# Last expert pair of a two-layer MoE trunk: its output added through a weighted slot matrix on TensorE, not through memory

## The chip, the cores and the metric

The kernel runs on one core of a Trainium2 chip, as one launch. The metric is the time of the whole launch on the device in microseconds, as the median of several executions. The core has five engines with queues of their own: TensorE (PE), VectorE (DVE), ScalarE (ACT), GpSimd (POOL) and SyncE (SP), which here only issues DMAs. They meet through semaphores alone.

## The reference

A trunk of two layers works on 512 tokens of width 1024. In each layer there are two attention kinds behind one projection, then a mixture of 32 experts, of which every token uses two, then a gated embedding. Only the last two parts matter here.

```python
def hier_moe(x, w_rg, b_rg, w_re, b_re, w_gate, w_up, w_down):
    ...
    top_w = jax.nn.softmax(top_l, axis=-1) * gp
    expert_id = g * EXPERTS_PER_GROUP + top_i
    combine = jnp.sum(jax.nn.one_hot(expert_id, N_EXPERTS, dtype=jnp.float32) * top_w[..., None], axis=1)
    y = jnp.zeros_like(tf)
    for e in range(N_EXPERTS):
        hid = jax.nn.silu(t @ w_gate[e]) * (t @ w_up[e])
        y = y + combine[:, e:e + 1] * (hid @ w_down[e]).astype(jnp.float32)
    return y.astype(x.dtype).reshape(b, s, d)
...
        h = h + hier_moe(rmsnorm(h, g_moe[i]), w_rg[i], b_rg[i], w_re[i], b_re[i],
                         w_gate[i], w_up[i], w_down[i])

        gate = jax.nn.sigmoid((rmsnorm(h, g_ple[i]) @ w_pg[i]).astype(jnp.float32))
        h = h + (gate * (p[i] @ w_pe[i]).astype(jnp.float32)).astype(h.dtype)
```

## The kernel before

**Tiles.** The residual `h` stays in the core's memory as four tiles (`t` = 0 to 3) of 128 tokens by 1024. There is no scheduler: the order of every engine is the order in which its block is written, and each instruction waits for the semaphores named ahead of it.

**Expert pairs.** The experts run in 16 pairs (`pair`, on PE, ACT and DVE). An expert has 64 slots, so a pair fills 128 rows. POOL gathers the tokens of a pair from `x_rows` in memory (`gather`, L676). PE turns them, multiplies by the gate and up weights (L1866), turns the hidden rows (L1873) and multiplies by the down weights (L1883). ACT and DVE copy one half of the result each into `y_out` (L957, L1380), and POOL scatters its rows to `y_rows` in memory (L698), where each token has one row for its first and one for its second choice. The weights of a pair, 6.3 MB, go through a ring of three slots that SP refills. A token that finds no free slot goes into an overflow loop that every engine asks for after pair 15: it loads two values from `xtra_i` into registers and branches around the loop if there is nothing to do. With these inputs there is nothing to do.

**Back into the residual.** When pair 15 is scattered and the overflow is over (`x_over`, POOL L723), SP reads `y_rows` back, 1 MB for each tile (L533, three buffers `back`). DVE multiplies both rows by the token's two weights `top_w` and adds them to `h` (`combine`, L1483 and L1486), which releases `h_moe`.

**The gate stage.** For each tile ACT takes the mean square (L759), POOL its root (L599, L601), DVE scales the tile (`scaled`, L1100), PE turns it (`turn_tile`, L1565), ACT rounds it into `x_hi` (L972), DVE takes the rest into `x_lo` (`ple_split`, L1428), and PE multiplies by `w_pg`: eight units `k`, a tile and a half of the columns each, of 24 matmuls (L1952). The matrix `w_pg` is split likewise in 16 pieces: ACT makes `g_hi` (`gate_high`, L965), DVE `g_lo` (`gate_low`, L1420). Unit `k` wants the sigmoid of unit `k-2` (`gate`, L1003) off its bank; `embed` (L1494, L1496) adds the result to `h`. In the first layer the next layer's norm is woven in: `mean_square(3, t)`, `scaled_by`, and PE's `mix_turn` (L1572) between units.

Of the kernel before, what the change touches and what calls it, by code (L numbers as in the profile page):

```python
# [24 lines left out]
def _program(nc, io, out):  # L25
# [8 lines left out]
    P = 128  # L34
# [119 lines left out]
    gate_s = [cut(O_SB + b * HALF, HALF) for b in range(2)]  # L154
# [10 lines left out]
    g_lo = rounded("g_lo", LATENT, DC, D)  # L165
    v_lo = rounded("v_lo", ARENA, DC, SBW)
# [21 lines left out]
    sel_x = cut(XT + 2 * D, 2 * NT, SLOT)  # L188
# [138 lines left out]
    y_stored = [Signal(f"y_stored{b}", 16 * PAIRS // 2) for b in range(2)]  # L327
    y_free = Signal("y_free", PAIRS, 1)

    x_sel, x_row, x_idx, x_w, x_in = [nc.alloc_semaphore(n) for n in ("x_sel", "x_row", "x_idx", "x_w", "x_in")]  # L330
    x_T, x_silu, x_hid, x_hT, x_y, x_store = [nc.alloc_semaphore(n) for n in ("x_T", "x_silu", "x_hid", "x_hT", "x_y", "x_store")]
# [3 lines left out]
    x_over = Signal("x_over", 1)  # L335
    back_in = [Signal(f"back_in{t}", 16) for t in range(NT)]
# [12 lines left out]
    def alone(eng):  # L349


        eng.sem_inc(passed, 1)
# [52 lines left out]
    with nc.Block() as block:  # L405
# [3 lines left out]
        def _(sp):  # L409
# [32 lines left out]
            for L in range(DEPTH):  # L442

                sp.dma_start(w_r[:, :, 0:NG], io["w_rg"].rearrange("l (p c) n -> l p c n", c=DC)[L]).then_inc(r_in.sem, 16)
                sp.dma_start(w_r[:, :, NG:NR], io["w_re"].rearrange("l (p c) n -> l p c n", c=DC)[L]).then_inc(r_in.sem, 16)
                sp.wait_ge(v_done.sem, v_done.at(L, NT))
# [58 lines left out]
                pg_v = io["w_pg"].rearrange("l (p c) n -> l p c n", c=DC)  # L505
                for k in range(2):
                    cols = slice(k * HALF, (k + 1) * HALF)
                    sp.dma_start(w_g[:, :, cols], pg_v[L][:, :, cols]).then_inc(w_g_in[k].sem, 16)
                sp.wait_ge(dn_done.sem, dn_done.at(L, PAIRS))
# [5 lines left out]
                with sp.If(n_xtra > 0):  # L515
                    with sp.Fori(0, XTRA) as j:
                        with sp.If(j < n_xtra):
                            sp.wait_ge(x_idx, so_far + j + 1)
                            alone(sp)
                            e = sp.value_load(xtra_i[0:1, bass.ds(j + 2, 1)], min_val=0, max_val=NE - 1)  # L520
                            one = w_pair[0][:, 0]
# [3 lines left out]
                        sp.nop()  # L525
                sp.nop()

                sp.wait_ge(x_over.sem, x_over.at(L, 1))
                for t in range(NT):
                    if t == NT - 1:  # L530
                        sp.dma_start(emb[:, 0], emb_v[0]).then_inc(emb_in[0].sem, 16)
                        sp.wait_ge(h_moe.sem, h_moe.at(L, 1))
                    sp.dma_start(back[t % 3], y_rows.rearrange("(a t p) d -> t p a d", a=2, p=P)[t]).then_inc(back_in[t].sem, 16)  # L533

                for t in range(1, NT):
                    sp.dma_start(emb[:, t], emb_v[t]).then_inc(emb_in[t].sem, 16)
                if L + 1 < DEPTH:
                    load_v(L + 1)
# [12 lines left out]
        def _(pool):  # L551
# [25 lines left out]
            pool.memset(xtra_f[:], 0.0).then_inc(made, 1)  # L577
            pool.iota(expert_no[:], [[1, NE]], base=0, channel_multiplier=0,
# [12 lines left out]
            pool.wait_ge(made, 21 + ROPE // 2)  # L591
# [12 lines left out]
            for L in range(DEPTH):  # L604
# [81 lines left out]

                def stored_rows(n):
# [4 lines left out]
                for n in range(PAIRS):  # L692
# [9 lines left out]
                stored_rows(PAIRS - 1)  # L702
# [5 lines left out]
                with pool.If(n_xtra > 0):  # L708
                    with pool.Fori(0, XTRA) as j:
                        with pool.If(j < n_xtra):  # L710
                            pool.wait_ge(x_idx, so_far + j + 1)
# [4 lines left out]
                            pool.wait_ge(x_y, so_far + j + 1)  # L716
# [7 lines left out]
                pool.sem_inc(x_over.sem, 1)  # L724

                for t in range(2 * NT, 3 * NT):
                    root(rstd[:, t:t + 1], ms[:, t:t + 1], squared, squared.at(L, t + 1), rooted)
                if L + 1 < DEPTH:
# [94 lines left out]

# [1164 lines left out]
```

## Time and profile before

| | us |
|---|---|
| median of 3 runs | 1343.86 (1342.4 to 1344.16) |
| the profiled execution | 1348.19 |
| its span, first to last instruction | 1346.2 |
| PE busy (share of the span) | 1135.2 (84%) |
| DVE busy | 508.8 (38%) |
| ACT busy | 375.3 (28%) |
| POOL busy | 207.6 (15%) |

The shares are means over stages with different limits, so the stage is read from its own rows: the chain of waits says what ended last at each step, and the timeline of an engine says when it worked and what it waited for. All times in the rows are microseconds from the span's start. "issue" in a chain is time in which an engine waited for nothing that the profile shows, and an engine's name with a q behind it is that engine's instruction queue.

### The profile page before, as it was taken

To read this page: it belongs to the slowest core of one execution; us is meant where nothing else is said; L and a number is where in the kernel's file an instruction comes from. 1 tells how busy PE (TensorE), PEld (TensorE's weight loads), DVE (VectorE), ACT (ScalarE), POOL (GpSimd) and SP (SyncE) were. 2 spreads that over 40 slices of the span, in tenths; PEclk is the share of its full clock that TensorE was granted. 3 is DMA by queue.
4 is the path that set the end of the run, shared out by engine and by line. 5 is a ranking of instruction groups with operands and counts; after the bars stand their busy time and mean duration, and the time that the engine had idled before them with its cause. 6 is when DMAs were issued, how large, how long until landed. Compare 5 with 4: busy or idle time off the path is not lost.

```text
span 1346.2 us, 14614 instructions
## 1 busy us (share of the span) xinstructions
PE 1135.2 (84%) x5620; PEld 668.2 (50%) x5620; DVE 508.8 (38%) x1013; ACT 375.3 (28%) x809; POOL 207.6 (15%) x273
## 2 busy tenths in 40 slices
PE   6999888999699887764999989799988988878386
PEld 5887555555333222313878865465543333322165
DVE  6335635433522111126543553473343121111453
ACT  5235545401111101124332454461020111111322
POOL 4004420101111111001120242201011111000001
PEclk9999998999799989996999998999998998889688
DMA  8210004222999999976041100135069999999702
GB/s 256 83 67 1 1 1 172 114 105 100 360 419 419 420 422 420 419 296 250 1 152 60 67 1 1 39 134 204 31 261 373 418 420 420 422 420 409 295 10 78
DMA packets 70189, 287.49 MB, mean 214 GB/s; under 512 B 17264, under 2 KB 18288, under 8 KB 46320
## 3 DMA queue, kind: packets, MB, share of 16 engines
q1 hardware_dynamic: 60912, 269.87, 50.0%
q0 software_dynamic: 9216, 16.80, 3.3%
q8 instruction: 40, 0.66, 0.2%
q14 instruction: 21, 0.17, 0.0%
HBM read 276.15 MB, written 27.26 MB: 225 GB/s over the span
## 4 chain that ended last, share of the span: by engine, by line
PE 58%; DMA 20%; DVE 11%; ACT 6%; SPq 3%; issue 2%; POOL 0%; POOLq 0%; DVEq 0%; ACTq 0%
PE bank L1866 10%; DMA low<-in_w_up 9%; PE bank L1790 8%; DMA high<-in_w_up 8%; PE bank L1618 6%; PE bank L1952 5%; PE bank L1594 4%; PE bank L1631 3%; PE bank L1883 3%; PE bank L1582 3%; PE bank L1642 3%; PE bank L1712 2%; PE bank L1704 2%; PE bank L1825 2%; ACT high L913 2%
## 5 line engine op out<-in xcount | busy, mean ns | idle before, releaser
L1373 DVE TENSOR_TENSOR high<-high,bank 128x256 f32<-128x256 f32 x32 | 19.3, 604 | 265.5 <-ACT high L952 265.5
L1790 PE MATMUL bank<-low,high 128*128 128x512 f32 x256 | 113.2, 595 | 0.0
L1866 PE MATMUL bank<-low,high 128*64 128x512 f32 x384 | 91.1, 629 | 12.8 <-DMA low<-in_w_up 12.8
L1883 PE MATMUL bank<-low,high 128*64 128x512 f32 x352 | 80.4, 598 | 12.0 <-ACT high L954 12.0
L1866 PE MATMUL bank<-low 128*64 128x512 f32 x320 | 76.3, 631 | 16.2 <-DMA low<-in_w_up 16.2
L952 ACT ACTIVATE high<-bank 128x256 f32<-128x256 f32 x32 | 12.3, 383 | 272.9 <-PE bank L1866 272.9
L649 POOL TENSOR_TENSOR low<-low 128x128 f32<-128x128 f32 (+3 forms) x64 | 65.5, 1043 | 137.7 <-DVE low L1200 137.7
L1790 PEld LDWEIGHTS bank<-low,high 128*128 128x128 f32 x256 | 47.4, 190 | 53.9 <-issue 53.9
L676 POOL DMA_INDIRECT low<-x_rows,tok_i x32 | 32.8, 1026 | 238.0 <-PE bank L1852 204.7
L698 POOL DMA_INDIRECT y_rows<-high,row_i x32 | 32.4, 1012 | 223.5 <-DVE high L1380 223.5
L1866 PEld LDWEIGHTS bank<-low,high 128*64 128x64 f32 x384 | 30.8, 145 | 71.5 <-issue 69.3
L1380 DVE COPY high<-bank 128x512 f32<-128x512 f32 x32 | 22.1, 692 | 115.6 <-PE bank L1883 115.6
L1952 PE MATMUL bank<-g_hi,x_hi 128*128 128x512 f32 x128 | 54.3, 424 | 12.2 <-DVE x_lo L1428 12.2
L759 ACT ACTIVATE junk<-low 128x1024 bf16<-128x1024 f32 x24 | 25.3, 1056 | 133.6 <-DVE low L1270 89.5
L1866 PE MATMUL bank<-high,low 128*64 128x512 f32 x192 | 48.8, 666 | 14.0 <-DMA high<-in_w_up 14.0
L790 ACT ACTIVATE w_hi<-low 128x512 fp32r<-128x512 f32 (+1 forms) x64 | 35.3, 558 | 83.9 <-PE bank L1618 62.2
L1866 PEld LDWEIGHTS bank<-low 128*64 128x64 f32 x320 | 24.9, 146 | 66.5 <-issue 53.6
L1565 PE MATMUL bank<-ident,high 128*128 128x128 f32 x128 | 18.4, 292 | 41.7 <-DVE high L1100 41.7
L957 ACT ACTIVATE high<-bank 128x512 f32<-128x512 f32 x32 | 19.1, 597 | 122.3 <-PE bank L1883 122.3
L1952 PE MATMUL bank<-g_lo,x_hi 128*128 128x512 f32 x128 | 52.7, 411 | 0.0
L1952 PE MATMUL bank<-g_hi,x_lo 128*128 128x512 f32 x128 | 52.6, 411 | 0.0
L1852 PE MATMUL bank<-ident,low 128*128 128x128 f32 x256 | 38.4, 298 | 16.3 <-DMA low<-x_rows,tok_i 13.3
(260 smaller groups left out, 2254.9 us busy)
## 6 DMA issues: line engine op xcount, KB each, us to landing
low<-in_w_down SPq DMA_DIRECT2D x22, 2048.0 KB, 31.0
low<-in_w_gate SPq DMA_DIRECT2D x20, 2048.0 KB, 28.4
low<-in_w_up SPq DMA_DIRECT2D x20, 2048.0 KB, 32.9
high<-in_w_gate SPq DMA_DIRECT2D x10, 2048.0 KB, 28.4
high<-in_w_up SPq DMA_DIRECT2D x10, 2048.0 KB, 34.8
high<-in_w_down SPq DMA_DIRECT2D x10, 2048.0 KB, 35.4
low<-in_w_in SPq DMA_DIRECT2D x6, 2048.0 KB, 13.8
low<-in_w_out SPq DMA_DIRECT2D x2, 4096.0 KB, 12.7
```

Source lines behind the costliest of these rows:

```text
L649: pool.tensor_tensor(take[:, u % 2, s, S - n:S], take[:, u % 2, s, S - n:S], stay[:, u % 2, s, S - n + 1:S + 1], ALU.mult).then_inc(sb_w.s ...
L790: act.activation(unit_high(k), unit_weights(k), ACT.Copy).then_inc(hi_ready.sem, 1)
L1582: last = pe.matmul(ps(t), x[:, c, t * P:(t + 1) * P], w[:, c], start=(c == 0 and j == 0), stop=(c == DC - 1 and j == 2))
L1594: last = pe.matmul(ps(t, n), x[:, c, t * P:(t + 1) * P], w, start=(first and j == 0), stop=(final and j == 2))
L1618: last = pe.matmul(ps(4 + m % 4), w[:, c], x[:, 4 * ch + c], start=(ch == 0 and c == 0 and i == 0), stop=(ch == 1 and c == 3 and i == 2))
L1631: pe.matmul(ps(banks + s, n), q(m, s, qb), k(m, s, n), start=True, stop=False)
L1642: last = pe.matmul(ps(to, P, off=qb * P, lo=HD * s, hi=HD * (s + 1)), v[:, kb, hd * HD:(hd + 1) * HD], w[:, u % 2, s, kb * P:(kb + 1) * P] ...
L1790: last = pe.matmul(ps(2 * (k % 2) + kind), oT[kind][:, m, t * P:(t + 1) * P], w_o[:, c, half * HALF:(half + 1) * HALF], start=(m == 0), st ...
L1852: last = pe.transpose(ps(c // 4, P, off=(c % 4) * P), tok_x[b][:, c * P:(c + 1) * P], ident[:])
L1866: last = pe.matmul(ps(2 + b, lo=SLOT * e, hi=SLOT * (e + 1)), xgT[b][:, c, SLOT * e:SLOT * (e + 1)], w_gu[2 * slot + e][:, :, c], start=(c ...
L1883: last = pe.matmul(ps(6 + half, lo=SLOT * e, hi=SLOT * (e + 1)), hidT[b][:, j, SLOT * e:SLOT * (e + 1)], w_dn[2 * slot + e][:, j, half * H ...
L1952: last = pe.matmul(ps(6 + k % 2), x[:, c, t * P:(t + 1) * P], w[:, c, cols], start=(c == 0 and j == 0), stop=(c == DC - 1 and j == 2))
```

## The change

Pair 15 is no longer scattered to memory. Ahead of the pairs POOL builds `last_sel`, for each tile a 128 by 128 matrix that has a token's weight where the token holds a slot of pair 15, and `back_w`, the two weights with the same tokens set to zero. Between pairs 14 and 15 every engine asks for the overflow, PE turns the four matrices into bank 4, and ACT copies them out (`last_T`). When pair 15's `y_out` is there, PE multiplies it with `last_T` into two banks for each tile (`last_rows`), and DVE adds these to `h` (`from_banks`). The other rows are read back from `y_rows` once pair 14 is scattered and added with `back_w` (`from_memory`). As rows of pair 15 are never written now, `y_rows` is filled with zeros once, by eight DMAs at the start of the first layer.

The right half of `w_pg` is loaded behind two of the read-backs instead of with the left half. The banks that `turn_tile` uses are 0 and 1 for all tiles, and the next layer's first weights (`load_v`) wait for the whole residual. Line numbers of the changed kernel are some 60 to 90 higher at the same code.

```diff
-    back = [cut(XT - 2 * (3 - b) * D, 2, D) for b in range(3)]
+    back = [cut(at, 2, D) for at in (LATENT + DC * D, ARENA, ARENA + 2 * D, ARENA)]
...
         def _(sp):
...
+                if L == 0:
+                    sp.wait_ge(const_ready.sem, 1)
+                    for k in range(2 * NT):
+                        sp.dma_start(y_rows[k * P:(k + 1) * P], zeros).then_inc(y_zeroed, 16)
...
+                load_gates(0)
                 sp.wait_ge(x_over.sem, x_over.at(L, 1))
-                for t in range(NT):
-                    if t == NT - 1:
-                        sp.dma_start(emb[:, 0], emb_v[0]).then_inc(emb_in[0].sem, 16)
-                        sp.wait_ge(h_moe.sem, h_moe.at(L, 1))
-                    sp.dma_start(back[t % 3], y_rows.rearrange("(a t p) d -> t p a d", a=2, p=P)[t]).then_inc(back_in[t].sem, 16)
+                for b in range(2):
+                    sp.wait_ge(y_stored[b].sem, y_stored[b].at(L, 16 * (PAIRS // 2 - b)))
+                load_back(0)
+                load_back(1)
+                load_gates(1)
+                load_back(2)
+                sp.wait_ge(dn_done.sem, dn_done.at(L, PAIRS))
+                sp.dma_start(emb[:, 0], emb_v[0]).then_inc(emb_in[0].sem, 16)
+                sp.wait_ge(h_moe.sem, h_moe.at(L, 2))
+                load_back(3)
...
         def _(pool):
...
+                pool.tensor_tensor(last_prod.rearrange("p a k s -> p (a k) s"), sel_rank.rearrange("p k (e s) -> p (k e) s", e=2),
+                                   last_c.rearrange("p k e -> p (k e)").unsqueeze(2).to_broadcast([P, 4 * NT, SLOT]), ALU.mult
+                                   ).then_inc(step.add(L), 1)
...
+                pool.wait_ge(slots_ready.sem, slots_ready.at(L, 1))
+                alone(pool)
+                pool.tensor_tensor(last_sel.rearrange("p t (e s) -> p (t e) s", e=2), last_prod[:, 0], last_prod[:, 1],
+                                   ALU.add).then_inc(last_ready.sem, 1)
...
         def _(act):
...
+                act.wait_ge(last_ready.sem, last_ready.at(L, 1))
...
+                act.activation(last_T, ps(4).rearrange("p (a b) -> p a b", a=NT), ACT.Copy).then_inc(last_turned.sem, 1)
+                pair(PAIRS - 1, 1)
+                for c in range(5):
+                    gate_high(0, c)
+                mean_square(2, 0, h_moe, 1)
+                for c in range(5, DC):
+                    gate_high(0, c)
+                ple_high(0)
+                mean_square(2, 1, h_moe, 2)
                 for c in range(DC):
                     gate_high(1, c)
-                mean_square(2, 0, h_moe, 1)
-                mean_square(2, 1, h_moe, 2)
-                ple_high(0)
                 mean_square(2, 2, h_moe, 3)
-                mean_square(2, 3, h_moe, 4)
...
                     gate(0)
                     ple_high(1)
+                    mean_square(2, 3, h_moe, 4)
                     gate(1)
...
         def _(dve):
...
+                def from_memory(t):
+                    dve.wait_ge(back_in[t].sem, back_in[t].at(L, 16))
+                    for a in range(2):
+                        dve.scalar_tensor_tensor(h[:, t], back[t][:, a], back_w[:, a, t:t + 1], h[:, t], ALU.mult,
+                                                 ALU.add).then_inc(step.add(L), 1)
+                        step.wait(L)
+                def from_banks(t):
+                    dve.wait_ge(last_done.sem, last_done.at(L, t + 1))
+                    dve.tensor_tensor(h[:, t], h[:, t], ps2(2 * (t % 3) if t < 3 else 2, D), ALU.add).then_inc(h_moe.sem, 1)
...
         def _(pe):
...
+                for t in range(NT):
+                    last = pe.transpose(ps(4, P, off=t * P), last_sel[:, t], ident[:])
+                last.then_inc(last_flip.sem, 1)
+                pair(PAIRS - 1, (PAIRS - 1) // RING, (PAIRS - 1) % 6, False, True)
+                pe.wait_ge(y_act.sem, y_act.at(L, PAIRS))
+                pe.wait_ge(y_dve.sem, y_dve.at(L, PAIRS))
+                pe.wait_ge(last_turned.sem, last_turned.at(L, 1))
+                def last_rows(t, b):
+                    for half in range(2):
+                        last = pe.matmul(ps(b + half), last_T[:, t], y_out[1][:, half * HALF:(half + 1) * HALF], start=True, stop=True)
+                    last.then_inc(last_done.sem, 1)
+                for t in range(NT - 1):
+                    last_rows(t, 2 * t)
```

DVE after the pairs, first layer. Before, L1420 is `gate_low`, L1483 and L1486 `combine`, L1100 `scaled`, L1428 `ple_split`; eight more `gate_low` stand ahead of the overflow question, and so ahead of the first row:

```order
L1420 SCALAR_TENSOR_TENSOR g_lo<-high,g_norm,g_hi 128x512 x2
L1483 SCALAR_TENSOR_TENSOR low<-low,top_w 128x1024
L1486 SCALAR_TENSOR_TENSOR low<-low,top_w 128x1024
L1420 SCALAR_TENSOR_TENSOR g_lo<-high,g_norm,g_hi 128x512 x3
L1100 TENSOR_SCALAR high<-low,rstd 128x128x8
```

Now, with L1552 `from_memory`, L1559 `from_banks`, L1488 `gate_low`, L1165 `scaled` and L1496 `ple_split`, from pair 15's copy on:

```order
L1445 COPY high<-bank 128x512
L1552 SCALAR_TENSOR_TENSOR low<-high,low 128x1024 x2
L1559 TENSOR_TENSOR low<-low,bank 128x1024
L1488 SCALAR_TENSOR_TENSOR g_lo<-high,g_norm,g_hi 128x512 x5
L1165 TENSOR_SCALAR high<-low,rstd 128x128x8
L1488 SCALAR_TENSOR_TENSOR g_lo<-high,g_norm,g_hi 128x512 x3
L1496 TENSOR_TENSOR x_lo<-bank,x_hi 128x4x128 x2
L1552 SCALAR_TENSOR_TENSOR low<-high,low 128x1024 x2
L1559 TENSOR_TENSOR low<-low,bank 128x1024
L1488 SCALAR_TENSOR_TENSOR g_lo<-high,g_norm,g_hi 128x512 x2
L1165 TENSOR_SCALAR high<-low,rstd 128x128x8
L1488 SCALAR_TENSOR_TENSOR g_lo<-high,g_norm,g_hi 128x512 x6
```

All 16 `gate_low` now stand behind pair 15's copy and among the adds of the first two tiles, and each tile has one more add.

PE around pairs 14 and 15, first layer. Before, L1883 is the down matmul, L1866 gate and up, L1873 the turn of the hidden rows, L1907 to L1909 the overflow question; the first two rows are pair 14's:

```order
L1873 MATMUL bank<-ident,high 128x128 x2
L1883 MATMUL bank<-low,high 64x512 x8
L1866 MATMUL bank<-low 64x512 x16
L1873 MATMUL bank<-ident,high 128x128 x2
L1883 MATMUL bank<-low,high 64x512 x8
L1907 TENSOR_LOAD xtra_i
```

Now, with L1961 the down matmul of pair 14 and L1982 to L1984 the overflow question:

```order
L1951 MATMUL bank<-ident,high 128x128 x2
L1961 MATMUL bank<-low,high 64x512 x8
L1982 TENSOR_LOAD xtra_i
L1982 ISA x2
L1983 TENSOR_LOAD xtra_i
L1983 ISA x2
L1984 COMPARE_AND_BRANCH
```

and behind the loop, with L2021 the turn of `last_sel`, L1944 to L1961 pair 15, L2031 `last_rows` and L1643 `turn_tile`:

```order
L1984 UNCONDITIONAL_BRANCH
L2021 MATMUL bank<-ident,high 128x128 x4
L1944 MATMUL bank<-low 64x512 x16
L1951 MATMUL bank<-ident,high 128x128 x2
L1961 MATMUL bank<-low,high 64x512 x8
L2031 MATMUL bank<-high 128x512 x6
L1643 MATMUL bank<-ident,high 128x128 x8
```

The question and four turns stand between pair 14's last and pair 15's first matmul, and six matmuls are new between pair 15 and the gate stage.

## Rows read from the trace of the kernel before

**Rows 1.** Chain of waits, first layer: start us, us, what.
```profile
596.11 0.70 DVE high L1380
...
597.65 6.13 DMA y_rows<-high,row_i
...
605.56 4.78 DMA low<-y_rows
...
611.69 1.29 DVE low L1486
...
628.30 1.16 ACT junk L759 x2
...
630.55 1.41 DVE high L1100
...
639.34 7.37 PE bank L1952 x24
...
647.58 5.46 PE bank L1952 x24
```
**Rows 2.** Chain of waits, second layer, the same places.
```profile
1255.09 0.70 DVE high L1380
...
1297.84 7.38 PE bank L1952 x24
```
**Rows 3.** Timeline of DVE, first layer: start, us, operation, [idle before <-releaser].
```profile
598.30 5.39 DVE L1420 SCALAR_TENSOR_TENSOR g_lo<-high,g_norm,g_hi 128x512 fp32r<-128x512 f32 x8 [1.50 <-ACT g_hi L965]
...
621.35 1.29 DVE L1428 TENSOR_TENSOR x_lo<-bank,x_hi 128x512 fp32r<-128x512 f32 x2 [1.90 <-ACT x_hi L972]
...
641.75 0.69 DVE L1494 TENSOR_TENSOR high<-high,low 128x512 f32<-128x512 f32 x1
```
**Rows 4.** Timeline of ACT, first layer.
```profile
597.54 5.01 ACT L965 ACTIVATE g_hi<-high,g_norm 128x512 fp32r<-128x512 f32 x8 [0.84 <-DMA high<-in_w_pg]
...
635.59 1.28 ACT L1003 ACT_TABLE_LOAD   x1
...
637.38 1.08 ACT L972 ACTIVATE x_hi<-bank 128x512 fp32r<-128x512 f32 x2
```
**Rows 5.** Timeline of PE, first layer: pair 14's down matmuls, the gate stage's first turn.
```profile
579.69 3.65 PE L1883 MATMUL bank<-low,high 128*64 128x512 f32 x16 [0.47 <-ACT high L954]
...
617.11 1.97 PE L1565 MATMUL bank<-ident,high 128*128 128x128 f32 x8 [21.05 <-DVE high L1100]
```
**Rows 6.** Queues of PE and ACT at the overflow question: ns min/median/max, first to last start.
```profile
L1907 PEldq TENSOR_LOAD <-xtra_i x2: 305/396/488, 596.9 to 1255.9; - x2
...
L1909 PEldq COMPARE_BRANCH  x2: 212/218/223, 598.6 to 1257.2; - x2
...
L980 ACTq TENSOR_LOAD <-xtra_i x2: 281/282/282, 598.4 to 1256.1; - x2
```
**Rows 7.** Timeline of POOL, first layer: the scatter of pair 14.
```profile
584.92 0.98 POOL L698 DMA_INDIRECT y_rows<-high,row_i  x1 [13.44 <-DVE high L1380]
```
**Rows 8.** DMA issues from 583 to 586 us: the same scatter, last number us to landing.
```profile
y_rows<-high,row_i POOLq DMA_INDIRECT x1, 7.5
```
**Rows 9.** POOL by shape: busy us, mean ns of one, idle before.
```profile
L649 POOL TENSOR_TENSOR low<-low 128x512 f32<-128x512 f32 x16 | 25.8, 1630 | 35.1 <-DVE low L1200 35.1
...
L612 POOL TENSOR_TENSOR x_lo<-low,x_hi 128x1024 fp32r<-128x1024 f32 x6 | 15.6, 2606 | 21.1 <-ACT x_hi L773 21.1
```
**Rows 10.** Timelines of DVE and ACT, second layer: last slot number, pair 0's first silu.
```profile
1025.74 0.17 DVE L1407 TENSOR_SCALAR slot_f<-slot_f 128x8 f32<-128x8 f32 x1
...
1025.80 0.38 ACT L952 ACTIVATE high<-bank 128x256 f32<-128x256 f32 x1 [17.54 <-PE bank L1866]
```
**Rows 11.** Busy times by stretch: last three numbers PE's granted clock, DMA share, GB/s.
```profile
600.00:605.00 5.00, 0.00 (x0) 0.00 (x0) 3.69 (x6) 2.55 (x5) 0.00 (x0) 0.50 0.09 36
1025.00:1030.00 5.00, 4.21 (x24) 1.98 (x22) 2.67 (x7) 0.77 (x2) 0.99 (x1) 1.00 1.02 421
```
**Rows 12.** DMA queues of the page: the packets that bring instructions.
```profile
q8 instruction: 40, 0.66, 0.2%
```

More of the change, by code:

```diff
@@ L165, in _program @@
     g_lo = rounded("g_lo", LATENT, DC, D)
+    gate_s = [cut(V_HI + DC * SBW + b * HALF, HALF) for b in range(2)]
     v_lo = rounded("v_lo", ARENA, DC, SBW)
@@ L187, in _program @@
     sel_tok = cut(R1 + 768, 2 * NT, NE)
-    sel_x = cut(XT + 2 * D, 2 * NT, SLOT)
+    sel_x = cut(XN + 3 * DE, 2 * NT, SLOT)
+    last_prod = cut(Y_AT + D, 2, 2 * NT, SLOT)
+    last_sel = cut(XN + 6 * DE, NT, P)
+    last_c = cut(R1 + 144, 2 * NT, 2)
+    last_T = cut(Y_AT + 2 * D, NT, P)
+    back_w = cut(Y_AT + 3 * D, 2, NT)
+    kept = cut(Y_AT + 3 * D + 2 * NT, 2, NT)
+    zeros = cut(LATENT, D)
+    FREE = 1
     steps7 = cut(ARENA + 2 * EXPERT, NE, 7)
@@ L335, in _program @@
     x_over = Signal("x_over", 1)
+    last_ready, last_flip, last_turned, last_done = [Signal(f"last_{n}", m) for n, m in (("ready", 1), ("flip", 1), ("turned", 1), ("done", NT))]
+    y_zeroed = nc.alloc_semaphore("y_zeroed")
     back_in = [Signal(f"back_in{t}", 16) for t in range(NT)]
@@ L577, in _ @@
             pool.memset(xtra_f[:], 0.0).then_inc(made, 1)
+            pool.memset(zeros, 0.0).then_inc(made, 1)
             pool.iota(expert_no[:], [[1, NE]], base=0, channel_multiplier=0,
@@ L691, in _ @@
                 to_row = dict(bounds_check=2 * S - 1, oob_is_err=False)
-                for n in range(PAIRS):
+                for n in range(PAIRS - 1):
                     if n + 4 < PAIRS:
@@ L972, in ple_high @@
                         act.activation(x_hi[:, 4 * g:4 * g + 4, t * P:(t + 1) * P],
-                                       ps(2 * (t % 2) + g).rearrange("p (a b) -> p a b", a=4), ACT.Copy).then_inc(ple_hi.sem, 1)
-                for c in range(DC):
-                    gate_high(0, c)
+                                       ps(g).rearrange("p (a b) -> p a b", a=4), ACT.Copy).then_inc(ple_hi.sem, 1)
                 act.wait_ge(slots_ready.sem, slots_ready.at(L, 1))
@@ L1409, in _ @@
                 alone(dve)
+                dve.wait_ge(last_ready.sem, last_ready.at(L, 1))
+                alone(dve)
                 with dve.Fori(0, PAIRS // 6) as i:
@@ L1413, in _ @@
                         pair(6 * i + r, r, True)
-                for n in range(PAIRS // 6 * 6, PAIRS):
+                for n in range(PAIRS // 6 * 6, PAIRS - 1):
                     pair(n, n % 6, n + 2 < PAIRS)
@@ L1427, in ple_split @@
                         at = (slice(None), slice(4 * g, 4 * g + 4), slice(t * P, (t + 1) * P))
-                        dve.tensor_tensor(x_lo[at], ps(2 * (t % 2) + g).rearrange("p (a b) -> p a b", a=4), x_hi[at].bitcast(fp32),
+                        dve.tensor_tensor(x_lo[at], ps(g).rearrange("p (a b) -> p a b", a=4), x_hi[at].bitcast(fp32),
                                           ALU.subtract).then_inc(ple_lo.sem, 1)
-                for c in range(DC):
-                    gate_low(0, c)
-                dve.wait_ge(y_free.sem, y_free.at(L, PAIRS + 1))
                 alone(dve)
@@ L1898, in _ @@
                         pair(6 * i + r, 2 * i + r // RING, r, True)
-                for n in range(PAIRS // 6 * 6, PAIRS):
-                    pair(n, n // RING, n % 6, n + 2 < PAIRS, n == PAIRS - 1)
-                pe.wait_ge(y_act.sem, y_act.at(L, PAIRS))
-                pe.wait_ge(y_dve.sem, y_dve.at(L, PAIRS))
+                for n in range(PAIRS // 6 * 6, PAIRS - 1):
+                    pair(n, n // RING, n % 6, n + 2 < PAIRS)
                 pe.wait_ge(slots_ready.sem, slots_ready.at(L, 1))
@@ L1939, in _ @@
                 pe.nop()
+                pe.wait_ge(last_ready.sem, last_ready.at(L, 1))
+                for t in range(NT):
[11 more added lines that the diff above has]
+                    last_rows(t, 2 * t)
                 turn_tile(2, 0, 0)
```

174 lines of the change are left out of this document (103 added, 71 removed).

## The prediction

> **What bounds the kernel now.** I read the chain of waits first, around the end of the pairs in both layers. In the first layer it runs from DVE's copy of pair 15 (ends at 596.8) into the scatter of that pair (6.1 us), the read-back (4.8 us), DVE's adds (the first tile is whole at 613.0) and through a long exchange of small steps among ACT, POOL, DVE and PE to the third gate unit, k = 2, at 639.3 [rows 1]. From there on the chain lies on PE, unit after unit. So the stretch to read is from the copy's end, which I call T0, to the start of k = 2: 639.3 - 596.8 = 42.5 us in the first layer and 1297.8 - 1255.8 = 42.0 us in the second [rows 1, 2]. Then the engines' timelines: while the scatter and the read-back run, ACT and DVE have the splitting of w_pg to do, 8 pieces in 5.0 us on ACT and 8 in 5.4 us on DVE for each half [rows 3, 4], so half of what fills the wait is work that has to be done anyway. PE stands still for 21 us and its granted clock is at 0.50, the lower level of 1.2 GHz [rows 5, 11].
>
> **What is removed and what takes its place.** Gone from the path are the scatter of pair 15, the overflow question behind it, the read-back and one of the two reasons to wait for memory. The splitting loses its cover: 16 pieces of 0.63 us on ACT and of 0.67 us on DVE now stand between the adds. So I don't subtract the wait; I lay the new order out from T0, with the durations of before.
>
> The units are: an add of one read-back row, 1.3 us, two for a tile, 2.6 [rows 1]; a piece of g_lo 0.67 [rows 3] and of g_hi 0.63 [rows 4]; a mean square 1.16, then POOL's root up to DVE's start, 630.55 - 629.46 = 1.1; scaling 1.3 to 1.4, I take 1.3 [rows 1]; the turn of a tile 2.0 on a cold PE [rows 5], which I halve to 1.0 on a warm one; x_hi 0.6 for its first half, then x_lo 1.3 for both [rows 3, 4]; the table load and one sigmoid on ACT 637.4 - 635.6 = 1.8 [rows 4]; a gate unit 7.4 after a gap and 5.5 without one [rows 1]. One unit is not in the trace: an add of 1024 columns out of two banks. x_lo reads two times 512 columns out of banks in 1.3 us [rows 3]; a copy of 512 columns costs 0.7 [rows 1]. I take 1.25 and keep 1.2 to 1.4.
>
> First tile: memory adds to T0 + 2.6, bank add to 3.85, mean square to 5.0, root to 6.1. DVE does five pieces of g_lo meanwhile, to 7.2, and so scales late, to 8.5 (before it started on the root). Turn to 10.5, x_hi to 11.1, x_lo to 12.4: the first gate unit starts at T0 + 12.4, and k = 0 ends at 19.8.
>
> Second tile: DVE's adds run from 12.4 to 16.3. Only then ACT takes the mean square, to 17.5, and only behind that the right half of g_hi, which stands after it in its order, so DVE's two pieces of g_lo end at 19.4 and the scaling at 20.7. PE turns the tile to 21.7 and does k = 1 to 27.2; the six pieces of g_lo that are left end at 24.7, ahead of what PE needs.
>
> Third tile: adds from 24.7 to 28.5, mean square to 29.7, table load and sigmoid to 31.5, x_hi of the second tile to 32.1, x_lo to 33.4. k = 2 starts at T0 + 33.4. It is the DVE and ACT chain that ends last there; PE has been done for 6 us. Against 42.5 and 42.0 that is **9.1 us and 8.6 us** less.
>
> **What is given back.**
>
> First, PE's sequence between pairs 14 and 15. The question costs 596.9 to 598.8 = 1.9 us in the first layer and 1.5 us in the second when PE has nothing else to do [rows 6]. Its ends are nothing and 1.9 us: nothing, if PE's queue goes on to it while the 16 down matmuls of pair 14 (3.65 us, [rows 5]) still run. ACT did just that: its value load ran at 598.4, inside its eight pieces from 597.5 to 602.6 [rows 4, 6]. No row shows it for PE. I take nothing for the question, nearest to ACT's row; the other end is a rival below. The four turns can't hide: the eight of a tile take some 1.0 us warm, so 0.5 us a layer. By "Advanced Engine Details and Errata" of the Trainium skill (Sequencer Loop), engine instructions are pushed into a queue and further ones are read while a control instruction runs. By that the question would be free here as well.
>
> Second, the read-back of tile 0 now waits for the scatter of pair 14, which is issued at 584.9 and lands 7.5 us later, at 592.4 [rows 7, 8]. A read-back landed 4.8 us after its issue on an idle queue [rows 1]: 597.2, against T0 = 597.3 with the turns. But the queue isn't quite idle: the left half of w_pg was still awaited at 597.5 [rows 4], then with the right half among it, which now comes later. From nothing to 3 us a layer; I take 1.0.
>
> Third, only in the first layer: DVE does the fourth tile's adds after x_lo of the second, where they were done before it. From k = 2's start (X): scaling of the third tile to X + 1.3, adds to 5.2, mean square to 6.3, root to 7.4, scaling to 8.7. Two embed units of two operations of 0.7 each [rows 3] end at 10.1 and 11.5. ACT's sigmoid of k = 2 waits for the first, 10.7; x_hi 11.8; the next layer's first mean square 13.0, root 14.1, scaling 15.4. PE reaches mix_turn behind k = 3 at 7.4 + 1.0 + 5.5 = 13.9, so it waits 1.5 us there. In the second layer there is no mix_turn, and x_lo of the third tile is ready at 13.1, in time.
>
> **What is hidden.** POOL's eight added operations ahead of the pairs hold back ACT and DVE (last_ready). The large ones are 1024 columns, 2.6 us, and 512 columns, 1.3 to 1.6 us [rows 9]; the first comes while DVE still works on the slots, the second behind the last slot number. In the second layer that ends at 1025.9, and pair 0's silu started at 1025.8 [rows 10], so pair 0 is up to 1.8 us late. Its cover is the weight stream: from there the DMAs are 1.02 busy at 421 GB/s [rows 11], and the pairs behind wait for weights anyway. Without that cover it would cost 0.5 to 1.8 us a layer. The eight DMAs of zeros (4 MB, some 10 us at that rate) stand behind the first weights on SP, ahead of a wait for the first projection; POOL's memset of the zeros (under 1 us) stands ahead of the constants. Nothing of either is on the path; I keep 0 to 1 us. The right half of w_pg is wanted from T0 + 17.5 on and the read-backs of tiles 1 to 3 from 12.4, 24.7 and X + 1.3 on; at 2.4 us for 1 MB they are there. load_v waits for the fourth tile at X + 5.2 and has 2 MB, 5 us, to bring until the v pieces behind k = 4.
>
> **The sum.** First layer: 9.1 - 0.5 - 1.0 - 1.5 = 6.1. Second: 8.6 - 0.5 - 1.0 = 7.1. Together 13.2 us off the profiled execution's 1348.2 us (span 1346.2): 1335.0. The median of the runs is 4.3 us lower than that execution, and the same 13 us off 1343.9 give **1331 us**. Its own ends: no wait for tile 0, no wait at mix_turn, 16.7 off, 1327; both waits full (3 us a layer), 1 us for the zeros, 8 off, 1336.
>
> **The rivals.**
>
> PE's queue does wait for its matmuls. Then the question costs 1.5 to 1.9 us in each layer, ahead of pair 15, with nothing to cover it; for it speaks that no row shows PE loading a value while matmuls run, against it ACT's row. 13.2 - 3.4 = 9.8 off: 1334 us.
>
> The clock stays low longer. PE now stands still for some 6 us ahead of k = 2, where the gap was 2.6 us, and k = 2 took 7.4 us instead of 5.5 after that gap [rows 1]. If all of its 24 matmuls ran at the lower level, it would take 10.9: 3.5 us more in each layer, 1338 us. Against it: k = 0 came after 21 us of standstill and a turn, and took no longer than k = 2. By "TensorE: Matmul & The Clock Gate" of the Trainium skill (Why this matters for your kernels), a gap between bursts of matmuls puts the array back to the lower clock; by that the change pays here for standing still, and the price is this rival's.
>
> It doesn't do what it says: the read-back takes the place of the scatter. If tile 0's rows land behind the remaining w_pg and not beside it, at some 11 us after their issue (the 7.5 us of a scatter in a full queue and half as much again), DVE waits 6 us a layer: 10 us of the 13 are gone, 1341 us.
>
> Slower than before: PE's branch around the overflow loop now falls where the DMAs are full. Instructions come by DMA too [rows 12]. If the code behind the loop isn't in the core, PE waits for a fetch; a small DMA in that full queue takes 7.5 us [rows 8]. The fetch has 1.7 us of cover, what is left of pair 14's 3.65 us after the question. Two fetches one after the other, 15 us less 1.7, in each layer would give 1331 + 26 = 1357 us; it turns slower from 8.3 us of fetch a layer on, as 6.6 us a layer is what there is to lose. For it: in before PE branched with an idle queue and had 20 us of nothing behind it. Against it: PE jumps back in its pair loop under the same load, and there the chain shows only weights.
>
> **How the numbers follow.** Forecast 0.60 (1331), PE's queue waits 0.14 (1334), clock 0.10 (1338), read-back 0.06 (1341), fetch 0.06 (1357), none of these 0.04, half of it within 0.2%. A difference under 0.2% (2.7 us) can't be told from none. Faster 0.60 + 0.14 + 0.10 + 0.05 = 0.89 (of the read-back, 0.01 goes to no change); same 0.03, with 0.02 of the rest; slower 0.08. The range takes in the forecast's own ends, PE's queue and nearly all of the clock: 1326 to 1338.
>
> **What would show it.** In the profile after: no scatter behind the last pair's copy; the first gate matmul 12 to 14 us after that copy and k = 2 some 33 to 36; pair 14's last down matmul and pair 15's first gate matmul 0.5 us apart (2.4 if PE's queue waits, over 8 if a fetch does); DVE's first add of read-back rows within 1 us of the copy's end, released by DVE itself or by the DMA; PE waiting 1 to 2 us at mix_turn in the first layer alone; the first gate units at the same mix of clock levels as before. A first gate matmul later than T0 + 20 would make it wrong, and so would a later end of pair 15.

## The result

The changed kernel takes **1339.53 us** in the median of nine runs (1336.30 to 1342.29), the kernel before 1344.16 (1341.02 to 1346.57) beside it. The ratio is 0.9956, with a 95% interval of 0.9944 to 0.9969: 4.2 to 7.5 us off (0.31% to 0.56% of 1344.16). The two medians alone differ by 4.6 us. Faster, as forecast, but above the upper end of the forecast's range (1338).

The page and two stretches of the profiled execution after (1336.30 us, span 1334.5):

```profile
span 1334.5 us, 14726 instructions
PE 1156.3 (87%) x5660; PEld 676.9 (51%) x5660; DVE 521.0 (39%) x1021; ACT 374.3 (28%) x809; POOL 217.2 (16%) x288
```

The chain of waits from pair 15's copy on, first layer (start us, us, what). It answers to [rows 1]:

```profile
596.80 0.69 DVE high L1445
597.50 1.21 DVE low L1552
...
600.05 1.22 DVE low L1559
601.27 3.31 DVE g_lo L1488 x5
604.58 1.22 DVE high L1165
...
607.66 1.23 DVE x_lo L1496 x2
608.90 1.20 DVE low L1552
...
629.94 8.17 PE bank L2047 x24
638.11 0.87 PE bank L1643 x8
```

No scatter and no read-back of rows stands behind pair 15's copy on the chain any more. DVE goes on without a wait, and k = 2 starts at 629.94 - 597.50 = 32.4 us behind T0, where it was 42.5. In the second layer it is 32.5 (1285.36 against a copy that ends at 1252.89). So this one execution shows more than was forecast for the stage. It is the fastest of its nine, and the one profiled before was above the range of its runs, so the difference of these two (11.9 us) says little. Two things in it pointed at the loss. Pair 0 starts late. ACT's timeline there:

```profile
368.34 1.28 ACT L1005 ACT_TABLE_LOAD   x1 [22.39 <-POOL high L732]
369.63 0.38 ACT L1005 ACTIVATE high<-bank 128x256 f32<-128x256 f32 x1
```

And PE's timeline at pair 0's turn and down matmuls, at pair 14's gate and up matmuls, and at the seam of pairs 14 and 15:

```profile
370.71 0.69 PE L1951 MATMUL bank<-ident,high 128*128 128x128 f32 x2 [4.75 <-DVE high L1438]
372.07 5.47 PE L1961 MATMUL bank<-low,high 128*64 128x512 f32 x16 [0.67 <-ACT high L1007]
...
567.74 10.05 PE L1944 MATMUL bank<-low,high 128*64 128x512 f32 x32 [3.28 <-DMA low<-in_w_up]
...
579.81 3.65 PE L1961 MATMUL bank<-low,high 128*64 128x512 f32 x16 [0.47 <-ACT high L1007]
583.40 0.66 PE L2021 MATMUL bank<-ident,high 128*128 128x128 f32 x4
583.99 7.09 PE L1944 MATMUL bank<-low 128*64 128x512 f32 x32
```

The table load of silu, which stood at 348.39 before, now waits with ACT for last_ready. PE stands still for 4.75 us and does pair 0's down matmuls in 5.47 us, where pair 14 takes 3.65. Pair 14's gate and up matmuls (x32 in the row) take 10.05 us, where pair 15's take 7.09. PE's granted clock was at 0.50, the lower level of 1.2 GHz, for the first of them, and 0.70 over all (the last three numbers are granted clock, DMA share and GB/s); over pair 15's it was 1.00:

```profile
567.74:577.80 10.06, 10.05 (x32) 3.16 (x32) 0.00 (x0) 0.00 (x0) 0.00 (x0) 0.70 1.03 416
```

Below, a pair 14 is called cold where it takes 8 us or more for these matmuls, and warm where it takes 7.1.

### The profile page after: what moved, and what is told of

It is laid out like the page before. It is cut to its first block, busy times and chain, and to the rows that moved or that the text cites. A ratio compares the mean times of both kernels' runs of the same rounds, so it can differ in the third digit from the quotient of the medians.

```text
span 1334.5 us, 14726 instructions
## 1 busy us (share of the span) xinstructions
PE 1156.3 (87%) x5660; PEld 676.9 (51%) x5660; DVE 521.0 (39%) x1021; ACT 374.3 (28%) x809; POOL 217.2 (16%) x288
## 4 chain that ended last, share of the span: by engine, by line
PE 61%; DMA 15%; DVE 13%; ACT 6%; SPq 2%; issue 2%; POOL 0%; DVEq 0%; POOLq 0%; ACTq 0%
DMA low<-in_w_up 11%; PE bank L1944 11%; PE bank L1868 8%; PE bank L1696 7%; PE bank L2047 5%; PE bank L1961 5%; PE bank L1672 4%; PE bank L1709 3%; PE bank L1660 3%; DMA high<-in_w_up 3%; PE bank L1720 3%; PE bank L1790 2%; PE bank L1782 2%; PE bank L1903 2%; DVE g_lo L1488 2%
## 5 line engine op out<-in xcount | busy, mean ns | idle before, releaser
L1944 PE MATMUL bank<-low,high 128*64 128x512 f32 x384 | 98.9, 674 | 21.1 <-DMA low<-in_w_up 21.1
L1961 PE MATMUL bank<-low,high 128*64 128x512 f32 x352 | 84.6, 624 | 12.0 <-ACT high L1007 12.0
L1944 PE MATMUL bank<-low 128*64 128x512 f32 x320 | 72.2, 604 | 9.4 <-DMA low<-in_w_up 9.4
L1944 PEld LDWEIGHTS bank<-low,high 128*64 128x64 f32 x384 | 33.0, 155 | 85.2 <-issue 85.2
L1961 PEld LDWEIGHTS bank<-low,high 128*64 128x64 f32 x352 | 25.9, 143 | 56.9 <-issue 46.9
L1944 PEld LDWEIGHTS bank<-low 128*64 128x64 f32 x320 | 24.1, 139 | 55.3 <-issue 47.1
L1265 DVE TENSOR_TENSOR_SCAN low<-low,ones 128x128 f32<-128x128 f32 (+3 forms) x64 | 49.2, 811 | 6.7 <-ACT low L907 6.6
L1930 PEld LDWEIGHTS bank<-ident,low 128*128 128x128 f32 x256 | 30.3, 151 | 39.1 <-issue 39.1
```

The costliest lines, as they stand in the source:

```text
L1265: dve.tensor_tensor_scan(run, run, ones[:, 0:1].to_broadcast([P, n]), 1.0, ALU.mult, ALU.mult).then_inc(sb_scan.sem, 1)
L1944: last = pe.matmul(ps(2 + b, lo=SLOT * e, hi=SLOT * (e + 1)), xgT[b][:, c, SLOT * e:SLOT * (e + 1)], w_gu[2 * slot + e][:, :, c], start=(c ...
L1961: last = pe.matmul(ps(6 + half, lo=SLOT * e, hi=SLOT * (e + 1)), hidT[b][:, j, SLOT * e:SLOT * (e + 1)], w_dn[2 * slot + e][:, j, half * H ...
```

## The experiments

A stands for "the late pair 0 is what is lost", B for "the weight stream hides it", C for "it shifts the pairs' clock". D, E and F came up on the way. Times are medians of runs beside the kernel before on the same chip, and ratios are the recorded ones; three of the kernels are the changed one again, as a mark on each chip.

| kernel | us | ratio to before | 95% interval |
|---|---|---|---|
| e1 late wait | 1337.39 | 0.9943 | 0.9925 to 0.9961 |
| e2 before, with POOL's operations and the wait | 1344.28 | 0.9996 | 0.9982 to 1.0011 |
| e3 before again | 1344.38 | 0.9995 | 0.9980 to 1.0011 |
| e4 changed again (chip of e1 to e3) | 1337.67 | 0.9951 | 0.9932 to 0.9970 |
| e5 read-back alone | 1337.22 | 0.9934 | 0.9915 to 0.9952 |
| e6 late wait, read-back alone | 1333.75 | 0.9914 | 0.9895 to 0.9933 |
| e7 right half of w_pg first | 1348.49 | 1.0025 | 1.0011 to 1.0039 |
| e8 changed again (chip of e5 to e7) | 1335.27 | 0.9926 | 0.9910 to 0.9942 |
| f1 left half of w_pg split | **1331.67** | **0.9898** | 0.9878 to 0.9918 |
| f2 split, late wait | 1332.14 | 0.9898 | 0.9875 to 0.9921 |
| f3 changed again (chip of f1, f2) | 1336.94 | 0.9939 | 0.9918 to 0.9960 |

### e1 and e2: the wait ahead of pair 0

e1 moves it, on ACT and on DVE alike:

```diff
-                act.wait_ge(last_ready.sem, last_ready.at(L, 1))
-                alone(act)
                 with act.Fori(0, PAIRS // 2 - 1) as i:
...
                     act.wait_ge(y_free.sem, y_free.at(L, n))
+                    act.wait_ge(last_ready.sem, last_ready.at(L, 1))
                     act.activation(y_out[b][:, HALF:D], ps(7), ACT.Copy).then_inc(y_act.sem, 1)
```

> The changed kernel with one thing moved: ACT and DVE wait for last_ready at their first copy into y_out, not ahead of the pair loop. Theory A (the missing 8 us of the forecast are lost ahead of pair 0: the wait holds back silu, the ACT table load stands behind it, PE stands still 4 to 5 us and goes cold, and the weight stream doesn't absorb it): pair 0's silu starts within 1 us of the end of its gate and up matmuls, PE's gap there falls under 2 us, and the time falls by 5 to 8 us against the changed kernel, to 1332 to 1335. Theory B (the weight stream absorbs the late pair 0, as forecast; what is missing is that the gate stages of a median run save less, or that the execution profiled before was a slow one): the gap goes all the same, the time stays within 1.5 us of the changed kernel, 1338 to 1341. Theory C (the late pair 0 shifts which pairs wait long for weights, so that pair 14 runs at the low clock): pair 14's gate and up matmuls fall from 10 to 7 to 8.5 us and the time by 2 to 5 us, 1335 to 1338.

e2 adds POOL's block and both waits to the kernel before:

```diff
+                act.wait_ge(last_ready.sem, last_ready.at(L, 1))
+                alone(act)
                 with act.Fori(0, PAIRS // 2) as i:
```

> The kernel before with POOL's eight added operations and the two waits for last_ready ahead of the pair loop, and nothing else of the change (last_sel and back_w are made and not used). Theory A: slower than before by 5 to 8 us, 1349 to 1352. Theory B: within 1.5 us of before. Theory C: slower by 2 to 5 us, with a colder pair 14.

e1 did to pair 0 what it should. ACT's timeline in e1:

```profile
347.93 1.28 ACT L1005 ACT_TABLE_LOAD   x1
366.92 0.39 ACT L1005 ACTIVATE high<-bank 128x256 f32<-128x256 f32 x1 [17.71 <-PE bank L1942]
```

The table load is back at its early place, and PE's gap there is 2.01 us in place of 4.75 (the down matmuls behind it still take 5.10). The time stayed: 0.9943 against 0.9951 for the changed kernel on that chip (e4). In e2 pair 0 was as late as in the changed kernel. PE's timeline in e2:

```profile
372.23 0.54 PE L1903 MATMUL bank<-ident,high 128*128 128x128 f32 x2 [3.77 <-DVE high L1401]
373.45 6.52 PE L1913 MATMUL bank<-low,high 128*64 128x512 f32 x16 [0.67 <-ACT high L982]
```

That cost nothing: 0.9996. Theory A falls by both. C falls too: in e1's profile pair 14 took 7.1 and 8.4 us, as C expected, and the time stayed; in e2's it took 9.8 and 10.1 at no cost. The weight stream does hide the late pair 0. What then is lost shows in the marks.

### e3, e4, e8, f3: the two kernels again

No edit.

> The kernel before once more, for a second profile. Theory B: its stretch from the end of the first layer's attention to the copy of pair 15 differs from the first profile's by 2 us or more, as much as that of the changed kernel does. Theories A and C: it agrees within 1.5 us a layer, and pair 14 takes 7 to 8.5 us again. The time: within 0.2% of before by either.

> The changed kernel once more, for a second profile and as the mark for the others on this chip: 0.9956 of before, 1338 to 1341. Theories A and C: pair 0's turn comes 4 to 5 us after its last gate and up matmul again. C: pair 14 takes 10 us again in both layers. B: the stages' lengths differ from the first profile by 2 us or more.

> The changed kernel as the mark on this chip, and a third profile of it. Both theories: 0.9950 to 0.9956 of before, 1337 to 1340. D: in each layer either pair 14's gate and up matmuls take 10 us and the first gate matmul starts 11.5 us after pair 15's copy, or they take 7 us and it starts 14 to 15 us after it.

> The changed kernel as the mark on this chip: 0.9926 to 0.9956 of before. In a layer where pair 14's gate and up matmuls take about 7 us, DVE waits 2 to 3 us for tile 0's rows and the first gate matmul starts 14 to 15.5 us behind pair 15's copy; where they take about 10 us, no wait and 11.5 us.

e3 agreed with the first profile of the kernel before, against what B expected of it: from the ranking matmuls (ahead of the pairs; they give each token its place within its expert) to the end of pair 15's copy 256.4 and 256.5 us in its layers, against 256.3 and 256.9. The changed kernel does not agree with itself. In e4's first layer and both layers of e8 and f3 pair 14 was warm, and DVE waited behind pair 15's copy. The chain of waits in f3, first layer:

```profile
580.04 0.70 DVE high L1445
...
581.57 7.60 DMA y_rows<-high,row_i
589.17 0.02 SPq L552
...
589.23 7.52 DMA high<-y_rows
...
596.78 1.29 DVE low L1552
...
605.24 1.98 PE bank L1643 x8
```

The chain doesn't run over pair 15 at all. It comes from the copy of pair 14, over its scatter and the read-back of tile 0, to DVE at 596.78, though pair 15's copy ended at 594.0. Per layer, from the timelines (us):

| | pair 14's gate and up matmuls | DVE's wait for tile 0's rows | first gate matmul behind pair 15's copy |
|---|---|---|---|
| first profile, both layers | 10.1, 10.0 | 0, 0 | 11.5, 11.5 |
| e4 | 7.1, 10.0 | 2.79, 0 | 15.2, 11.5 |
| e8 | 7.1, 7.1 | 2.81, 2.63 | 15.3, 15.1 |
| f3 | 7.1, 7.1 | 2.76, 2.54 | 15.2, 15.0 |

Either pair 14 is cold and ends up to 3 us later, or DVE waits nearly 3 us and PE, standing still for 5.73 us instead of 2.87, then turns the tile in 1.97 us instead of 1.09 (granted clock 0.50 and 1.00). PE's turn of tile 0, in the first profile and in f3:

```profile
605.85 1.09 PE L1643 MATMUL bank<-ident,high 128*128 128x128 f32 x8 [2.87 <-DVE high L1165]
```

```profile
605.24 1.97 PE L1643 MATMUL bank<-ident,high 128*128 128x128 f32 x8 [5.73 <-DVE high L1165]
```

Counted from the ranking matmuls, the gate stage begins at nearly the same time in both cases: its first matmul comes 271.2 to 272.8 us behind them in the four first layers and 271.7 to 273.6 in the second ones. The first profile happened to have a cold pair 14 in both layers. e1 had the wait as well, 2.73 us in its first layer and 1.28 in its second. Its early pair 0 doesn't show at pair 15's copy any more: that ends 256.7 and 256.9 us behind the ranking matmuls, and 256.7 to 258.6 in the warm layers of the marks.

What pair 14's clock goes with can be read off all traces. Where PE had waited 1.7 us or less for weights ahead of pair 14, it was warm, in 12 layers of 12. Where it had waited 3.3 us, it was cold in 11 of 14. What makes the wait the one or the other, no run shows.

### e5, e6, e7: what the read-back stands behind

Theory D put the wait down to the transfers around the read-back, E to the clock alone. e5:

```diff
                 load_back(0)
+                sp.wait_ge(back_in[0].sem, back_in[0].at(L, 16))
                 load_back(1)
                 load_gates(1)
```

> The changed kernel; SP issues the read-back of tile 0, waits until it has landed, and only then issues the read-back of tile 1, the right half of w_pg and the rest. Theory A has fallen (moving the wait for last_ready gave nothing, adding it to the kernel before cost nothing). Theory D: what ends last at pair 15's end is the DMA stream; tile 0's 1 MB shares the DMA engines with the 4 MB issued right behind it, lands 5.4 to 7.6 us after its issue, and where pair 14 ran warm DVE waits some 3 us for it. D expects a landing 3 to 5 us after the issue, no wait of DVE behind pair 15's copy, the first gate matmul 11.5 us behind it in both layers, and 2 to 5 us less than the changed kernel run beside it. Theory E (the missing part is the clock of pair 14 and the attention stages, which changes from run to run): the landing comes earlier all the same, the time stays within 1.5 us.

> Both edits: ACT and DVE wait for last_ready at their first copy into y_out, and SP waits for tile 0's read-back ahead of the rest. Theory D: the late wait gave nothing because the earlier end of pair 15 only met the read-back; with both, the end of pair 15 comes 256 to 257 us after the ranking matmuls in each layer, as in the kernel before, and the first gate matmul 11.5 us behind it: 5 to 8 us less than the changed kernel, 1330 to 1333. Theory E: within 1.5 us of the run with SP's wait alone.

e7:

```diff
+                load_gates(1)
                 load_back(0)
                 load_back(1)
-                load_gates(1)
                 load_back(2)
```

> The changed kernel with the right half of w_pg (2 MB) issued ahead of the read-back of tile 0 and not behind the one of tile 1: a dose of what theory D holds for the cause. D: tile 0 lands 2 to 4 us later, DVE waits 3 to 6 us in each layer, and the time rises by 3 to 8 us against the changed kernel. E, and my forecast's hidden read-back: within 1.5 us of it.

e5 missed what D expected. In its first layer, where pair 14 was warm, DVE waited 2.68 us as before, with a read-back of 7.4 us, and its median is not below the mark's (0.9934 against 0.9926). The 4 MB behind the read-back don't hold it up. e6 stands at 0.9914 against that mark, and the intervals overlap; one of its layers had a cold pair 14 (9.8 us) and no wait, the other (8.5 us) waited 1.17 us. It decides nothing. e7 gave the dose, larger than expected (3 to 6 us of wait, 3 to 8 in time). DVE's timeline in e7, first and second layer:

```profile
604.02 2.61 DVE L1552 SCALAR_TENSOR_TENSOR low<-high,low 128x1024 f32<-128x1024 f32 x2 [8.59 <-DMA high<-y_rows]
...
1266.22 2.60 DVE L1552 SCALAR_TENSOR_TENSOR low<-high,low 128x1024 f32<-128x1024 f32 x2 [8.32 <-DMA high<-y_rows]
```

Some 5.8 us more wait in each layer than in f3, and a kernel slower than before: 13 us above the mark. E falls by this, since pair 14 was warm in both layers, as in f3. What stands ahead in SP's queue counts, not what stands behind. The DMA issues (last number: us to landing) say it directly. In the first layer of f3, where the left half of w_pg was issued at 567.92 and the read-back at 589.23:

```profile
high<-in_w_pg SPq DMA_DIRECT2D x1, 2048.0 KB, 26.3
...
high<-y_rows SPq DMA_DIRECT2D x1, 1024.0 KB, 7.5
```

The left half lands at 594.2 and the read-back 2.6 us behind it, at 596.8. In the first profile the same two were issued at 566.18 and 591.79:

```profile
high<-in_w_pg SPq DMA_DIRECT2D x1, 2048.0 KB, 28.5
...
high<-y_rows SPq DMA_DIRECT2D x1, 1024.0 KB, 5.4
```

Landing at 594.7 and 597.2, 2.5 us behind, and T0 was 597.5. In e7 the right half, issued at 590.65, took 10.8 us to 601.4 and the read-back came at 604.0, 2.6 us behind. By "DMA: Bandwidth & Descriptors" of the Trainium skill (Queues, rings and completion order), the transfers of one issuing engine are consumed in ring order on each DMA engine. By that each DMA engine takes up its part of tile 0's rows only behind its part of what was issued before, and these three traces agree.

The queue ahead is not a full stream, though. In f3, just before and after the read-back was issued (last three numbers as above):

```profile
588.00:590.00 2.00, 0.81 (x4) 0.40 (x6) 0.60 (x1) 0.41 (x2) 0.00 (x0) 1.00 0.36 138
590.00:592.00 2.00, 2.00 (x12) 0.71 (x10) 0.00 (x0) 0.00 (x0) 0.00 (x0) 1.00 0.90 292
```

The DMA engines were busy for 0.36 of the time, and the left half still landed only at 594.2. So the mean load doesn't tell when the transfer ahead is done; that some engines were late with their parts fits this, but is not shown.

### f1 and f2: half of what stands ahead taken away

```diff
-                load_gates(0)
+                load_gates(0, 0, DC // 2, 0)
...
                 load_back(0)
+                load_gates(0, DC // 2, DC, 2)
                 load_back(1)
```

and ACT waits for the second part ahead of its fifth piece.

> The changed kernel with the left half of w_pg in two DMAs of 1 MB: the first four pieces where the whole stood, the other four behind the read-back of tile 0. Theory D in its second form: tile 0's rows come late not because of the 4 MB issued behind them (without those they took 7.4 us all the same), but because in SP's queue the left half of w_pg (2 MB, landing only at 596.8 us in the first layer) stands ahead of them. It expects the read-back some 2 us earlier, DVE's wait behind pair 15's copy at 0.7 us or less, and the first gate matmul 11.5 to 12.5 us behind that copy in both layers, also in a layer where pair 14 took 7.1 us. Time: 2 to 6 us below the changed kernel run beside it. Theory F (the read-back lands late because the scatter ahead of it lands late, 7.5 us after its issue, and the memory answers slowly): the wait stays 2.5 to 3 us where pair 14 is warm, and the time within 1.5 us.

> The same split, and the wait for last_ready moved to the first copy into y_out. Theory D: the late pair 0 has only been hidden behind the read-back; with the read-back out of the way the earlier pair 0 may show: 0 to 3 us below the run with the split alone, 4 to 8 below the changed kernel. Theory F: within 1.5 us of the changed kernel.

The chain of waits in f1, first layer, and DVE's timeline in its second:

```profile
581.94 7.51 DMA y_rows<-high,row_i
...
589.51 5.13 DMA high<-y_rows
...
594.67 1.30 DVE low L1555
...
627.75 7.13 PE bank L2050 x24
```

```profile
1246.22 2.60 DVE L1555 SCALAR_TENSOR_TENSOR low<-high,low 128x1024 f32<-128x1024 f32 x2 [1.41 <-DMA high<-y_rows]
```

The scatter took as long as in f3 (7.51 and 7.60 us), the read-back 5.13 in place of 7.52, with a warm pair 14 in both layers. DVE's waits fall to 0.29 and 1.41 us, and the first gate matmul comes 12.4 and 13.2 us behind the copy. The second layer is more than expected: its read-back took 6.41 us, though the first part of the left half had landed some 4 us before, and what held it there no run shows. The median is 5.3 us below the mark's, and no run of f1 overlaps f3's but for 0.2 us. F falls: the scatter did not change, and the wait did. f2 is no faster than f1 (0.9898 both), so the late pair 0 is free here as well; that part of D's expectation missed or is too small to see. In f2's profile pair 14 was cold in the first layer, without a wait, and warm in the second, with one of 1.01 us. f1 beats both kernels: by the medians it is 13.0 us below the kernel before, where the changed kernel on that chip is 7.7 below.

## Why the prediction was wrong, point by point

**What bounds, and the new order of the gate stage: right.** With no wait in it the stage came out as laid out. First gate matmul forecast at T0 + 12.4, shown at 11.5; the second tile's adds from 12.4 to 16.3, shown 608.90 to 612.67, which is 11.4 to 15.2; k = 2 at 33.4, shown at 32.4 and 32.5. The 1 us less is the first turn, taken at 2.0 us for a cold PE, which took 1.09. The bank add, 1.22 us, was bounded at 1.2 to 1.4.

**The read-back of tile 0: the step that failed.** Its term in the sum was 1.0 us a layer, out of a range of nothing to 3. It used a scatter of 7.5 us, which held (7.60), and a read-back of 4.8 us from an idle queue, which did not: 7.52. It named the left half of w_pg as still awaited at 597.5, and then counted only that the right half was out of the way. But the left half is 2 MB ahead in the same queue, and wherever it was loaded whole and stood last ahead of the read-back, the rows of tile 0 came 2.5 to 2.6 us behind it. The size that belonged there, with a warm pair 14, is the wait of 2.5 to 2.8 us. The cold turn behind that wait adds nothing to it, as the layout had counted a cold turn: its T0 + 33.4 and f3's waits of 2.76 and 2.54 us give k = 2 at 36.2 and 35.9, and f3 has it at 36.2 (630.20 - 594.02) and 36.0. With these waits the sum would have been 13.2 - 1.8 - 1.5 = 9.9 us off. The four measurements of the changed kernel (0.9926 to 0.9956) are 5.9 to 9.9 us off, so with a warm pair 14 in both layers this step accounts for 3.3 of the 3.3 to 7.3 us that are missing; the rest stays open. The rival on the read-back had the mechanism, rows that land behind the remaining w_pg and not beside it, at too high a price: a landing some 11 us after the issue and 6 us of wait a layer, where 7.5 and 2.5 to 2.8 were shown. That its 1341 us is close to the 1339.53 measured is luck. e7, with the right half ahead as well, waits 8.6 and 8.3 us.

**Where pair 14 is cold the wait is gone, and the time is not gained.** Then the copy itself is 3 us later. No step of the prediction spoke of the clock of pair 14. It asked of the copy's end only whether the turns and the question delay it, not how near the DMA stream already stood behind it. Over both cases the stretch from the first ranking matmul to the end of the last gate unit shows the size: 337.1 us in the first layer of both profiles of the kernel before, 331.9 to 333.5 (mean 332.7) in the four of the changed kernel; 335.3 and 336.3 in the second, 329.4 to 331.6 (mean 330.9) after. That is 4.4 and 4.9 us off, where the sum said 6.1 and 7.1. In f1 it is 330.5 and 326.5. Three of the four measurements show less than these 9.3 us, by 1.1 to 3.4; outside of that stretch the profiles differ among themselves by as much, whichever the kernel (320.2 to 323.3 us from the first layer's last gate unit to the second layer's ranking matmuls, over the profiles of both kernels and of e1 and e2), and where the rest goes stays open.

**The question and the turns between the pairs: right.** PE's four turns stand directly behind pair 14's down matmuls, 583.40 to 583.99, 0.6 us in place of 0.5. PE's queue had read the question before, from its first value load at 580.0 us to the end of its branch at 581.9, while these matmuls (579.81 to 583.46) ran. The rival with PE's queue (1.5 to 1.9 us) falls by these rows, and so does the instruction fetch. By "Advanced Engine Details and Errata" of the Trainium skill (Sequencer Loop), engine instructions are pushed into a queue and the next ones are read; by that the question is read while the queued matmuls run, and the trace agrees.

**Pair 0 held back: hidden as forecast, its size wrong.** Up to 1.8 us was forecast; pair 0's down matmuls in the profile after end 2.5 us later than before in the first layer (377.5 against 375.0), although its tokens were turned 3.0 us earlier, so 5.5 us are lost there. Two things were missed. ACT's table load queues behind the added wait. And DVE's slot arithmetic is held up for 1.6 us by POOL's product, as the last section shows. e2 puts the price of it all at nothing: -0.0018 to +0.0011.

**mix_turn and the clock at k = 2: the total right in the first layer, its parts not.** From k = 2's start to the end of the last gate unit the first layer takes 39.6 to 39.7 us in the four profiles of the changed kernel, against 38.2 before. That is the 1.5 us of the sum, but not where it was put: PE's wait at mix_turn was 0.48 us in the first profile and 0.90 in f3, and k = 2 took 8.17 and 7.68 us, not 7.4, behind gaps of 4.52 and 4.99 us (the clock rival said 10.9). In the second layer 0.1 to 0.8 us were given back where the sum had nothing.

**The zeros: not settled.** The first layer's ranking matmuls start at 337.2 to 340.1 us in the four profiles of the changed kernel and at 339.8 and 340.5 before, so nothing shows there; no run without the zeros was made.

With the wait shortened by the split, the forecast's own total is there: 13.0 us for f1 against 13.2, with waits left over, 0.29 and 1.41 us, that are about the 1.0 us a layer of the sum. That it is so near is in part luck. By layers f1's stretch from the ranking matmuls to the last gate unit is 6.6 and 9.3 us shorter than before, where the sum said 6.1 and 7.1, and in f2's profile, with the same split, it is 5.7 and 4.5.

## What to carry to other kernels

When a wait is taken off a path, follow the next transfer to its own place in its queue. Here its time from issue to landing went with what stood ahead of it (where pair 14 was warm, in the first layer: 5.1 us behind half of the 2 MB, 7.5 behind all of it, 12.8 with 2 MB more), and the 4.8 us read on an idle queue were a lower end, not the value to take. Ask when the transfer ahead lands, and if it isn't needed whole by then, split it around the urgent one. And before a difference of two profiles is explained, profile each kernel again: here the loss that looked plainest (pair 0) was free, and the one that counted did not occur in the first profile.

## What the runs showed of the hardware

DVE and POOL got in each other's way. POOL's timeline and then DVE's, in the profile after:

```profile
359.27 1.90 POOL L722 TENSOR_TENSOR high<-high,low 128x1024 f32<-128x1024 f32 x1
```

```profile
359.44 1.75 DVE L1454 TENSOR_TENSOR xtra_f<-xtra_f 128x1 f32<-128x1 f32 x1
```

An addition of one column took 1.75 us, up to the end of POOL's product of 1024 columns; in the kernel before, without that product, it takes 0.16. It is the same in the second layer (1.75) and in both layers of e2 (1.74). By "SBUF — State Buffer" of the Trainium skill (SBUF: two separate sides), the two engines share a pair of ports, and a DVE operation with two inputs in SBUF, as this one has, is blocked for the whole length of a GpSimd operation that reads SBUF and started first; these rows agree.
